# Two mixers' last steps in another order: packing, table loads, value products, gating and sums

## The chip, the cores and the metric

The program runs on one core of one Trainium2 chip, in one launch. The metric is the device time in microseconds (us), lower is better. The core has five engines with a queue of instructions each: PE (TensorE, products and transposes), ACT (ScalarE, functions of a table that is loaded first), DVE (VectorE, elementwise work and sums), POOL (GpSimd) and SP (SyncE, which here only issues weight transfers). An engine runs its queue in the order of the program text; between engines there are only semaphores. Sums and products land in eight PSUM banks (`bank[0]` to `bank[7]`).

## The reference, cut to what matters

256 tokens of 1024 values pass three blocks: a differential-attention mixer with a dense MLP, a recurrent (HGRN2) mixer with eight experts, and a third block that the change leaves alone. Both mixers end alike: heads of 128 values are normalized over their own values, laid beside the output of a small attention to 256 memory rows, and multiplied by a weight.

```
def diff_attention_mixer(h, mem, ...):            # mixer a
    q, k, v, qm = split(h @ w_in)
    o = (softmax(q1 k1 + bias) - lam * softmax(q2 k2 + bias)) @ v   # 6 heads
    o = rms_norm(o, subln_g) * (1.0 - lam_init)
    om = memory_attention(qm, mem, ...)           # 4 heads, here 2 pairs
    return concat([o, om]) @ w_out

def hgrn2_mixer(h, mem, ...):                     # mixer b
    q, fz, i, g, qm = split(h @ w_in)
    o = hgrn2_chunkwise(q, k, i, log_f)           # gated recurrence over the tokens, 6 heads
    o = rms_norm(o, out_norm_g) * silu(g)
    om = memory_attention(qm, mem, ...)
    return concat([o, om]) @ w_out
```

## The kernel before, in words

All of it is written by hand; what an engine does next is the next line of its own function, so moving a line moves the instruction.

**Weights.** Each weight comes as units of 128 x 2048 numbers into a ring of six buffers (`raw`, issued by SP). ACT rounds a unit to `w_hi` (`split_hi`, L1149), DVE forms the rest `w_lo` (`split_lo`, L1894), two buffers each; PE multiplies (`consume`, L3107): sixteen products with `w_hi`, eight with `w_lo`. A `split_hi` may run as soon as PE is through with the `w_hi` products of two units back and DVE has made that unit's `w_lo`; SP refills a raw buffer after both.

**Mixer b's projection** (`b_in`, 14 units, numbered 0 to 13 in blocks of two). Between units PE already works on the recurrence, which is a tree of seven levels and a last product over the tile (`tree_level(1)` behind unit 7, ... `tree_level(7)` behind unit 13, `tree_level(8)` later). For each level DVE multiplies queries and keys (`merge_queries`, `merge_keys`, L2082 to L2092) and keeps the level's part (`keep`, L2094), and ACT copies half of the keys into a dense tile that PE reads as weights (`pack(level)`, L1500), which waits for the keys of the level below. Once a block's two units are through, ACT copies its banks out (`leave_b`, L1488). The scores of the memory attention (L3277) need the last of these, `leave_b(6)`.

**Mixer b's end** (stage `hgrn`). PE: the scores of both memory pairs, `tree_level(8)`, the transposes of the two pairs' probabilities (`turn_probs`, L3280), the products of the tree with the values (`tree_products`, L3345, one call per tile of 128 tokens), the value products of the memory pairs (`value_products`, L3289), twelve products of zeros (`run_idle(12, 1)`, L3243), transposes of the normalized rows (`turn_mix`), product `b_out`. ACT: Silu of the gate columns, exponentials, copies of the transposes (`turned_out`, L1275), a Sqrt table load (`load_sqrt`, L1162), squares of the gated pieces, the root (`head_norm`). DVE: maxima, gating of the four pieces (L2477) mixed with sums of squares (`reduce`, L2471), the memory outputs (`value_out`, L2016), variance, reciprocal, normalization in three pieces of two heads (L2493).

**Mixer a's end** (stage `diff`). PE (L3518 to L3528): scores, transposes and value products of the last heads and of the second memory pair, `a_mems[1]`; then `run_idle(6, 0)`, `turn_mix`, product `a_out`. ACT (L1440 to L1448): exponentials, a Sqrt table load, the copies for `a_mems[1]`, the root for heads 0 to 3 (`diff_norm`). DVE: `head_scales(0, 4)` (L2336), `value_out` of head 4, `mix_lo` (L2348, the low halves of the transposed rows), then the split of the first `a_out` unit.

## Time and profile before

| | before |
|---|---|
| time, median of 3 runs | 1771.3 us (1770.91 to 1771.93) |
| the profiled execution's own time | 1769.35 us |
| its span in the trace | 1767.5 us |
| PE busy | 1734.7 us, 98% of the span |
| DVE, ACT busy | 1397.8 us (79%), 1121.2 us (63%) |
| granted PE clock, mean | 0.999 of full speed |
| HBM traffic | 297 GB/s over the span |

The span is the part of the time that the trace covers; the profiled execution spent 1.85 us around it. Busy shares are means over stages of different kinds: mixer a's end lies at about 110 to 132 us of the span, mixer b's projection at 337 to 431, its end at 431 to 452, product `b_out` from 452, the experts at about 487 to 1440. Which wait counts is read from the stage, on PE's rows first.

### The profile page before, as it was taken

Reading aid. Unit: us, or ns where it says so; the run is one execution under the profiler, and the core shown is the slowest. Engines: PE = TensorE matmul, PEld = TensorE weight load, DVE = VectorE, ACT = ScalarE, POOL = GpSimd, SP = SyncE. Lnnn points to the kernel's source line nnn. Section 1 sums busy time; section 2 is a strip of 40 time slices with the busy share of each in tenths; the row PEclk is TensorE's granted clock in tenths of the full one; section 3 lists DMA queues with packets and bytes.
Section 4 is the critical chain, followed back from the end, with each engine's and each line's share of the span. In section 5 each row is a group of like instructions: output and inputs, shape, how many; then the busy total and the mean of one; then the engine's idle time right before and its main releaser. Section 6 shows DMA issues by size and latency. Waiting matters only on the chain.

```text
span 1767.5 us, 21999 instructions
## 1 busy us (share of the span) xinstructions
PE 1734.7 (98%) x8267; PEld 1422.7 (80%) x8275; DVE 1397.8 (79%) x1224; ACT 1121.2 (63%) x1038; POOL 103.8 (6%) x146
## 2 busy tenths in 40 slices
PE   8989999999999999999999999999999999999998
PEld 6778888787778888888888888888888868878886
DVE  5657788766689888888888888888888987576555
ACT  6755444455567777777777777777777766653333
POOL 1111111110110000000000000000001010000000
PEclk9999999999999999999999999999999999999999
DMA  9727999662399999999999999999999986545550
GB/s 326 269 92 270 327 317 329 218 200 96 120 333 380 374 393 378 374 390 381 377 388 369 393 379 376 391 364 373 387 373 388 394 310 203 155 142 187 179 183 24
DMA packets 241627, 525.95 MB, mean 298 GB/s; under 512 B 16858, under 2 KB 48858, under 8 KB 241392
## 3 DMA queue, kind: packets, MB, share of 16 engines
q1 hardware_dynamic: 227856, 477.26, 74.8%
q0 software_dynamic: 13648, 47.29, 7.8%
q8 instruction: 64, 1.05, 0.2%
q14 instruction: 43, 0.35, 0.1%
q10 hardware_dynamic: 16, 0.00, 0.0%
HBM read 513.95 MB, written 10.53 MB: 297 GB/s over the span
## 4 chain that ended last, share of the span: by engine, by line
PE 91%; DVE 4%; ACT 2%; issue 2%; DMA 1%; DVEq 0%; SPq 0%; ACTq 0%
PE bank L3126 26%; PE bank L3118 26%; PE bank L3119 26%; PE bank L3168 2%; PE bank L3177 1%; PE bank L3186 1%; DVE w_lo L1901 1%; PE bank L3702 1%; ACT w_hi L1158 1%; DMA raw<-in_moe_w_down 1%; PE bank L3233 1%; PE bank L3296 1%; PE bank L3247 1%; PE bank L3144 0%; PE bank L4060 0%
## 5 line engine op out<-in xcount | busy, mean ns | idle before, releaser
L1901 DVE TENSOR_TENSOR w_lo<-raw,w_hi 128x2048 fp32r<-128x2048 f32 x453 | 1033.7, 2285 | 190.7 <-ACT w_hi L1158 179.8
L1158 ACT ACTIVATE w_hi<-raw 128x2048 fp32r<-128x2048 f32 x453 | 867.7, 1916 | 433.5 <-PE bank L3119 292.7
L3118 PE MATMUL bank<-w_hi,slot_hi 128*128 128x512 f32 x896 | 355.2, 396 | 0.0
L3119 PE MATMUL bank<-w_hi,slot_lo 128*128 128x512 f32 x896 | 349.3, 390 | 0.0
L3126 PE MATMUL bank<-w_lo,slot_hi 128*128 128x512 f32 x896 | 240.6, 390 | 1.6 <-DVE w_lo L1901 1.6
L3118 PE MATMUL bank<-w_hi,hT_hi 128*128 128x512 f32 (+1 forms) x568 | 222.8, 393 | 0.1
L3119 PE MATMUL bank<-w_hi,hT_lo 128*128 128x512 f32 (+1 forms) x568 | 219.2, 387 | 0.0
L3126 PEld LDWEIGHTS bank<-w_lo,slot_hi 128*128 128x128 f32 x896 | 167.7, 188 | 39.0 <-DVE w_lo L1901 3.9
L3118 PEld LDWEIGHTS bank<-w_hi,slot_hi 128*128 128x128 f32 x896 | 168.4, 188 | 33.3
L3119 PEld LDWEIGHTS bank<-w_hi,slot_lo 128*128 128x128 f32 x896 | 168.5, 188 | 33.2
L3118 PE MATMUL bank<-w_hi,e_hid_hi 128*128 128x512 f32 x440 | 171.3, 389 | 0.0
L3119 PE MATMUL bank<-w_hi,e_hid_lo 128*128 128x512 f32 x440 | 171.2, 389 | 0.0
L3126 PE MATMUL bank<-w_lo,hT_hi 128*128 128x512 f32 (+1 forms) x568 | 140.5, 389 | 0.0
L3118 PEld LDWEIGHTS bank<-w_hi,hT_hi 128*128 128x128 f32 x568 | 106.7, 188 | 22.1 <-issue 0.6
L3119 PEld LDWEIGHTS bank<-w_hi,hT_lo 128*128 128x128 f32 x568 | 106.8, 188 | 20.6
L3126 PEld LDWEIGHTS bank<-w_lo,hT_hi 128*128 128x128 f32 x568 | 104.6, 188 | 22.4 <-issue 1.7
L3126 PE MATMUL bank<-w_lo,e_hid_hi 128*128 128x512 f32 x440 | 117.6, 389 | 0.0
L3126 PEld LDWEIGHTS bank<-w_lo,e_hid_hi 128*128 128x128 f32 x440 | 82.6, 188 | 17.2
L3119 PEld LDWEIGHTS bank<-w_hi,e_hid_lo 128*128 128x128 f32 x440 | 82.6, 188 | 17.1
L3118 PEld LDWEIGHTS bank<-w_hi,e_hid_hi 128*128 128x128 f32 x440 | 82.6, 188 | 17.1
L3118 PE MATMUL bank<-w_hi,hid_hi 128*128 128x512 f32 x208 | 81.1, 390 | 0.0
L3119 PE MATMUL bank<-w_hi,hid_lo 128*128 128x512 f32 x208 | 81.0, 389 | 0.0
(456 smaller groups left out, 1564.8 us busy)
## 6 DMA issues: line engine op xcount, KB each, us to landing
raw<-in_moe_w_gate_up SPq DMA_DIRECT2D x448, 512.0 KB, 5.9
raw<-in_moe_w_down SPq DMA_DIRECT2D x224, 512.0 KB, 5.8
raw<-in_w_ff SPq DMA_DIRECT2D x64, 512.0 KB, 4.3
work<-in_w_ada POOLq DMA_DIRECT2D x48, 512.0 KB, 6.0
raw<-in_dense_w_gate_up SPq DMA_DIRECT2D x44, 512.0 KB, 5.5
raw<-in_b_w_in SPq DMA_DIRECT2D x24, 512.0 KB, 5.3
raw<-in_w_in SPq DMA_DIRECT2D x24, 512.0 KB, 4.6
raw<-in_dense_w_down SPq DMA_DIRECT2D x22, 512.0 KB, 5.4
```

Of the source, the lines that this page charges most:

```text
L1158: act.activation(w_hi[:, g % SPLIT, 0:n], raw[:, g % RING, 0:n], ACT.Copy).then_inc(R.hi, 1)
L1901: dve.tensor_tensor(w_lo[:, g % SPLIT, 0:n], raw[:, g % RING, 0:n], f32(w_hi[:, g % SPLIT, 0:n]), ALU.subtract).then_inc(R.lo, 1)
L3118: pe.matmul(out_, hi, w_hi[:, s, c:c + w], start=(start and n == 0), stop=False, skip_group_check=True)
L3119: mm = pe.matmul(out_, lo, w_hi[:, s, c:c + w], start=False, stop=False, skip_group_check=True)
L3126: mm = pe.matmul(out_, hi, w_lo[:, s, c:c + w], start=False, stop=(stop and n == len(terms) - 1), skip_group_check=True)
L3168: pe.matmul(out_, hT_hi[:, k, t * P:(t + 1) * P], w_hi[:, s, c:c + n], start=(start and k == 4 * h), stop=False, skip_group_check=True)
L3177: mm = pe.matmul(out_, hT_lo[:, k, t * P:(t + 1) * P], w_hi[:, s, c:c + n], start=False, stop=False, skip_group_check=True)
L3186: mm = pe.matmul(out_, hT_hi[:, k, t * P:(t + 1) * P], w_lo[:, s, c:c + n], start=False, stop=(not start and k == 4 * h + 3), skip_group_c ...
L3233: mm = pe.transpose(bank[b][:, i * P:(i + 1) * P], src[:, t, k * P:(k + 1) * P], ident)
L3247: pe.matmul(bank[b][:, :], zero[:, :], con[:, 0:SEQ].bitcast(BF16), start=True, stop=True, skip_group_check=True)
L3296: mm = pe.matmul(it.values[:, c:c + it.dv], w, v, start=(n == 0), stop=(n == len(terms) - 1))
L3702: mm = pe.transpose(bank[2 * p][:, k * P:(k + 1) * P], e_hid[:, k * P:(k + 1) * P], ident)
```

## The change

It moves instructions within the queues of ACT, PE and DVE; it adds one wait and takes away six of the products of zeros. Nothing is computed differently.

- ACT, mixer a: the Sqrt table load goes behind the copies for `a_mems[1]`.
- ACT, `b_in`: the loop is written out; each `pack` from level 4 on now stands behind the next weight splits instead of ahead of them, and `pack(7)` behind the first `b_out` split and the Silu table load.
- ACT, mixer b: squares of tile 0 go between the copies of the two memory pairs, those of tile 1 behind the second, the Sqrt load last.
- DVE, mixer b: all four gatings ahead of the sums; the memory outputs behind two thirds of the normalization.
- PE, mixer a: the six products of zeros and the value products of `a_mems[1]` ahead of the transposes of head 5.
- PE, mixer b: each tile's products ahead of the transposes of a memory pair; six products of zeros instead of twelve; ahead of `b_out` a new wait for the second memory pair's output (its value products stand in bank 2, which `b_out` overwrites).

The core of the diff:

```
@@ ACT, stage diff
                 probs(5)
+                turned_out(a_mems[1], None)
                 load_sqrt()
-                turned_out(a_mems[1], None)
                 diff_norm(0, 4)
@@ ACT, stage b_in (the old loop over j is replaced)
...
+                second(9)
+                leave_b(3)
+                early_turns("b_turn", B_TURNS, "amid")
+                pack(2)
+                second(10)
+                pack(3)
+                second(11)
+                leave_b(4)
+                pack(4)
+                second(12)
+                pack(5)
+                second(13)
+                leave_b(5)
+                pack(6)
                 split_hi(ring, G["b_out"], 0)
                 act.activation(early[:, 15:16], one_row[:, 2 * N_ADA - 1:2 * N_ADA], ACT.Silu)
+                pack(7)
                 leave_b(blocks - 1)
@@ ACT, stage hgrn
-                for it in b_items:
-                    turned_out(it, None)
-                load_sqrt()
-                for n, (t, h0, m) in enumerate(out_pieces(HG_HEADS)):
+                def squared(n):
+                    t, h0, m = out_pieces(HG_HEADS)[n]
                     act.wait_ge(*at("hgrn", "gated", n))
...
+                turned_out(b_items[0], None)
+                squared(0)
+                squared(1)
+                turned_out(b_items[1], None)
+                squared(2)
+                squared(3)
+                load_sqrt()
                 head_norm("hgrn")
@@ DVE, stage hgrn
-                    if n >= 1:
-                        reduce(n - 1)
+                for n in range(3):
+                    reduce(n)
                 reduce(3).then_inc(S(), 1)
-                last_sum = S.last()
-                for it in b_items:
-                    value_out(it)
-                dve.wait_ge(*last_sum)
+                dve.wait_ge(*S.last())
...
+                    if h == 4:
+                        for it in b_items:
+                            value_out(it)
                     dve.tensor_tensor(o, o, r.unsqueeze(3).broadcast_to([P, TILES, 2, P]), ALU.mult).then_inc(S("hgrn", "normed", h // 2), 1)
@@ PE, stage diff and a_out
                 value_products(a_items[4], at("diff5", "max"))
+                run_idle(6, 0)
+                value_products(a_mems[1], None)
                 turn_probs(a_items[5], None)
-                value_products(a_mems[1], None)
...
-                run_idle(6, 0)
@@ PE, stage hgrn and b_out
+                tree_products(0)
                 turn_probs(b_items[0], None)
-                tree_products(0)
+                tree_products(1)
                 turn_probs(b_items[1], None)
-                tree_products(1)
...
-                run_idle(12, 1)
+                run_idle(6, 1)
                 for n in range(2):
                     turn_mix(n)
+                pe.wait_ge(*at(b_items[1].tag, "out"))
```

ACT's queue at the end of mixer b's projection, before. `mix<-work` is a `pack` (the shape 128x2x12x32 is level 6, 128x2x6x64 level 7), `w_hi<-raw` a weight split (of units 12, 13 and the first of `b_out`), `proj<-bank` a `leave_b`, the table load that of Silu:

```order
L1507 ACTIVATE mix<-work 128x2x24x16
L1158 ACTIVATE w_hi<-raw 128x2048
L1507 ACTIVATE mix<-work 128x2x12x32
L1158 ACTIVATE w_hi<-raw 128x2048
L1496 ACTIVATE proj<-bank,scale_of 128x512 x2
L1507 ACTIVATE mix<-work 128x2x6x64
L1158 ACTIVATE w_hi<-raw 128x2048
L1534 ACT_TABLE_LOAD
L1534 ACTIVATE early<-one_row 128x1
L1496 ACTIVATE proj<-bank,scale_of 128x512 x2
L1540 ACTIVATE proj<-proj 128x2x768
```

The same place of ACT's queue after:

```order
L1158 ACTIVATE w_hi<-raw 128x2048
L1507 ACTIVATE mix<-work 128x2x24x16
L1158 ACTIVATE w_hi<-raw 128x2048
L1496 ACTIVATE proj<-bank,scale_of 128x512 x2
L1507 ACTIVATE mix<-work 128x2x12x32
L1158 ACTIVATE w_hi<-raw 128x2048
L1547 ACT_TABLE_LOAD
L1547 ACTIVATE early<-one_row 128x1
L1507 ACTIVATE mix<-work 128x2x6x64
L1496 ACTIVATE proj<-bank,scale_of 128x512 x2
L1554 ACTIVATE proj<-proj 128x2x768
```

The split of `b_out` and the Silu load stood between `pack(7)` and the last `leave_b`; now only `pack(7)` stands behind them.

PE's queue at mixer a's end, before. L3286 are transposes of probabilities (the x3 is head 5), L3296 value products (the one from `kv` is `a_mems[1]`), L3247 the products of zeros, L3233 `turn_mix`:

```order
L3286 MATMUL bank4<-con,work 128x128 x4
L3286 MATMUL bank5<-con,work 128x128 x4
L3296 MATMUL bank3<-proj,work 128x128 x3
L3286 MATMUL bank2<-con,work 128x128 x3
L3296 MATMUL bank4<-kv,work 128x64 x8
L3247 MATMUL bank0<-con,zero 128x512 x6
L3233 MATMUL bank6<-con,mix 128x128 x4
L3233 MATMUL bank7<-con,mix 128x128 x4
```

and after:

```order
L3307 MATMUL bank4<-con,work 128x128 x4
L3307 MATMUL bank5<-con,work 128x128 x4
L3317 MATMUL bank3<-proj,work 128x128 x3
L3268 MATMUL bank0<-con,zero 128x512 x6
L3317 MATMUL bank4<-kv,work 128x64 x8
L3307 MATMUL bank2<-con,work 128x128 x3
L3254 MATMUL bank6<-con,mix 128x128 x4
L3254 MATMUL bank7<-con,mix 128x128 x4
```

Head 5's transposes went from the head of this piece to behind the zeros and the value products; `turn_mix` follows them directly.

DVE's queue at mixer b's end, before. `mix<-bank,proj` is a gating, `headsq<-proj` a sum of squares, `mix<-bank,sums` a memory output, `mix<-mix,headsq` the normalization:

```order
L2477 TENSOR_TENSOR mix<-bank,proj 128x256
L2471 TENSOR_REDUCE headsq<-proj 128x4
L2477 TENSOR_TENSOR mix<-bank,proj 128x512
L2471 TENSOR_REDUCE headsq<-proj 128x2
L2477 TENSOR_TENSOR mix<-bank,proj 128x256
L2471 TENSOR_REDUCE headsq<-proj 128x4
L2471 TENSOR_REDUCE headsq<-proj 128x2
L2031 RECIPROCAL sums<-sums 128x4
L2034 TENSOR_TENSOR mix<-bank,sums 128x2x2x64
L2031 RECIPROCAL sums<-sums 128x4
L2034 TENSOR_TENSOR mix<-bank,sums 128x2x2x64
L2486 TENSOR_SCALAR headsq<-headsq 128x12
```

and after:

```order
L2498 TENSOR_TENSOR mix<-bank,proj 128x512
L2498 TENSOR_TENSOR mix<-bank,proj 128x256
L2492 TENSOR_REDUCE headsq<-proj 128x4
L2492 TENSOR_REDUCE headsq<-proj 128x2
L2492 TENSOR_REDUCE headsq<-proj 128x4
L2492 TENSOR_REDUCE headsq<-proj 128x2
L2504 TENSOR_SCALAR headsq<-headsq 128x12
L2506 RECIPROCAL headsq<-headsq 128x12
L2514 TENSOR_TENSOR mix<-mix,headsq 128x2x256 x2
L2052 RECIPROCAL sums<-sums 128x4
L2055 TENSOR_TENSOR mix<-bank,sums 128x2x2x64
L2052 RECIPROCAL sums<-sums 128x4
```

No sum stands ahead of a gating any more, and the memory outputs went from ahead of the variance to behind the second piece of the normalization.

## Rows read from the trace of the kernel before

**Rows 1.** Page, part 1: busy time, share and instructions of the engines.

```profile
PE 1734.7 (98%) x8267; PEld 1422.7 (80%) x8275; DVE 1397.8 (79%) x1224; ACT 1121.2 (63%) x1038; POOL 103.8 (6%) x146
```

**Rows 2.** PE's waits over the span: waited for, total, times, longest.

```profile
PE bank L3286 <- DVE work L2012: 4.6, 2, 2.7
```

**Rows 3.** Stretches: length, busy time of each engine, PE clock, DMA share, GB/s.

```profile
380.00:430.00 50.00, 49.60 (x292) 43.49 (x291) 38.94 (x49) 21.59 (x22) 0.00 (x0) 1.00 0.44 147
430.00:452.00 22.00, 17.80 (x143) 15.32 (x142) 14.47 (x33) 16.70 (x37) 0.00 (x0) 1.00 0.01 3
452.00:464.00 12.00, 11.83 (x59) 9.85 (x58) 9.34 (x7) 6.58 (x7) 0.00 (x0) 1.00 0.54 172
110.00:124.00 14.00, 9.39 (x77) 7.88 (x76) 9.71 (x38) 9.72 (x32) 2.17 (x3) 1.00 0.00 1
...
135.00:336.00 201.00, 200.93 (x914) 165.64 (x914) 158.81 (x145) 89.07 (x93) 23.84 (x45) 1.00 0.91 313
...
600.00:1400.00 800.00, 799.62 (x3640) 661.74 (x3639) 710.74 (x399) 602.09 (x406) 22.40 (x15) 1.00 1.03 381
```

**Rows 4.** Timeline, mixer a's end: start, us, instructions [idle before <- releaser].

```profile
118.41 1.06 ACT L1282 ACTIVATE work<-bank 128x512 f32<-128x512 f32 x2
...
119.58 0.55 PE L3286 MATMUL bank<-con,work 128*128 128x128 f32 x3 [2.71 <-DVE work L2012]
119.84 1.29 DVE L2336 TENSOR_TENSOR mix<-mix,headsq 128x512 f32<-128x512 f32 x2
...
121.91 1.24 PE L3247 MATMUL bank<-con,zero 128*128 128x512 bf16 x5
...
122.99 1.04 PE L3233 MATMUL bank<-con,mix 128*128 128x128 f32 x8
...
124.39 1.29 DVE L2348 TENSOR_TENSOR hT_lo<-bank,hT_hi 128x512 fp32r<-128x512 f32 x2 [2.25 <-ACT hT_hi L1454]
...
131.49 0.65 PE L3233 MATMUL bank<-con,mix 128*128 128x128 f32 x4 [0.17 <-DVE mix L2336]
```

**Rows 5.** Timeline, end of mixer b's projection.

```profile
428.23 0.85 ACT L1507 ACTIVATE mix<-work 128x768 f32<-128x768 f32 x1 [4.01 <-DVE work L2086]
...
429.32 1.50 PE L3330 MATMUL bank<-work,mix 128*128 128x128 f32 x12
...
430.89 1.28 ACT L1534 ACT_TABLE_LOAD   x1
...
432.29 1.25 ACT L1496 ACTIVATE proj<-bank,scale_of 128x512 f32<-128x512 f32 x2
...
433.60 2.00 PE L3277 MATMUL bank<-work 64*128 64x256 f32 x16 [2.77 <-ACT proj L1496]
```

**Rows 6.** Timeline, mixer b's end.

```profile
435.98 1.15 DVE L2104 COPY_PREDICATED work<-con,bank 128x256 f32<-128x256 uint32 x4
...
438.35 1.09 PE L3286 MATMUL bank<-con,plain 128*128 128x128 f32 x8 [1.23 <-ACT plain L1268]
...
442.06 1.09 ACT L1282 ACTIVATE plain<-bank 128x512 f32<-128x512 f32 x2 [0.21 <-PE bank L3286]
...
443.17 1.28 ACT L1166 ACT_TABLE_LOAD   x1
...
445.18 0.69 DVE L2471 TENSOR_REDUCE headsq<-proj 128x4 f32<-128x512 f32 x1 [3.71 <-ACT proj L1553]
...
446.50 1.04 ACT L1553 ACTIVATE proj<-bank 128x512 f32<-128x512 f32 x2 [1.08 <-DVE mix L2477]
...
449.85 1.90 DVE L2493 TENSOR_TENSOR mix<-mix,headsq 128x512 f32<-128x512 f32 x3
```

**Rows 7.** The chain that ended last, mixer b's end: start, us, what.

```profile
444.71 3.52 PE bank L3296 x32
...
448.28 2.54 PE bank L3247 x11
...
452.32 2.09 PE bank L3168 x8
```

More of the change, by code:

```diff
@@ L1507, in pack, with second @@
                     act.activation(hgrn.packed_keys(level), hgrn.even_keys(level), ACT.Copy).then_inc(S("hgrn", "packed", level), 1)
-                for j in range(blocks):
-                    if j > 0:
-                        split_hi(ring, G["b_in"] + 2 * j + 1, 0, 4 * COLS["b_in"][j][1])
-                        if j == 3:
-                            pack(1)
-                        leave_b(j - 1)
-                        if j == 4:
-                            early_turns("b_turn", B_TURNS, "amid")
-                            pack(2)
-                        if j == 5:
-                            pack(5)
-                        if j == 6:
-                            pack(7)
-                    if j + 1 < blocks:
-                        split_hi(ring, G["b_in"] + 2 * j + 2, 0, 4 * COLS["b_in"][j + 1][1])
-                    if j == 1 and have("ada"):
-                        act.wait_ge(ada_stored, 16 * QUADS)
+                def second(u):
+                    split_hi(ring, G["b_in"] + u, 0, 4 * COLS["b_in"][u // 2][1])
@@ L1526, in _, with turned @@
+                def turned(j):
                     for h in range(2):
                         early_turns("b_turn", B_TURNS, (j, h))
-                    if j == 4:
-                        pack(3)
-                        pack(4)
-                    if j == 5:
-                        pack(6)
+                second(2)
+                second(3)
+                leave_b(0)
+                second(4)
+                if have("ada"):
+                    act.wait_ge(ada_stored, 16 * QUADS)
+                turned(1)
@@ new lines, in _ @@
+                second(5)
+                leave_b(1)
+                second(6)
+                turned(2)
+                second(7)
+                pack(1)
+                leave_b(2)
+                second(8)
+                turned(3)
+                second(9)
[7 more added lines that the diff above has]
+                pack(4)
```

## The prediction

> **What bounds the kernel now.** I read the page's busy times first: PE is busy 98% of the span [rows 1], so what a reordering can give is what PE waits. The waits of PE come next. One row stands out, two waits of 2.7 us at most for the DVE rows of mixer a's probabilities, 4.6 us together [rows 2]. Then the stretches [rows 3], which say where PE has room: it fills 49.60 of 50 us at the end of mixer b's projection, 200.93 of 201 in the dense block and 799.62 of 800 in the experts, but 9.39 of 14 at mixer a's end (110 to 124) and 17.80 of 22 at mixer b's (430 to 452). So 4.6 and 4.2 us of idle PE are the most that the two ends hold, and the products of zeros, which count as busy, come on top. The timelines then show who is late there. In mixer a PE waits 2.71 us ahead of head 5's transposes at 119.58, and later DVE stands 2.25 us ahead of the low halves at 124.39 [rows 4]. In mixer b PE waits 2.77 us ahead of the memory scores at 433.60 for ACT's last copy out of the banks [rows 5], 1.23 us for the exponentials at 438.35, and behind its value products it fills time with zeros, since the normalization at 449.85 comes late; DVE itself stood 3.71 us for squares at 445.18 [rows 6, 7]. All times below are on this trace's clock.
>
> **Packing behind the splits (projection b).** PE is through with the last unit at 429.32, where level 7 begins, and with level 7 at 433.60 - 2.77 = 430.83 [rows 5]. ACT could copy the banks out from 429.4. It does so at 432.29, because it takes pack 7 (428.23 to 429.08), the first `b_out` split (until 430.89) and the Silu load (1.28) first. Moved ahead, split and load cost 1.8 + 1.4 = 3.2 us, and ACT stood idle for 4.01 us ahead of pack 7, so they are hidden there. Their input is there too: the last unit's 24 products take at most 6.3 us at the rate of eight in 2.09 [rows 7], so PE left the unit before it by 423.0. Then pack 7 ends at 429.1 even if DVE's keys come no earlier, and the copy runs 429.4 to 430.7 (1.25), the scores start at 430.85. That is the whole wait, 2.75 us. If the split could not run ahead, only the load's 1.4 us would be gained; 2.77 is the most. The earlier packs and splits lie beside a PE that does not wait there [rows 3]: I count nothing for them.
>
> **Mixer b's end.** Everything behind the scores moves by 2.75. DVE's keep of level 7 ends at 437.13 - 2.75 = 434.4, and PE is through with level 8 at 438.35 - 1.23 - 2.75 = 434.4 [rows 6], so the first tile's products, now first, need not wait, and cover the exponentials. From 438.35 to the value products at 444.71 the four groups (two transposes, two tiles' products) took 6.36 us [rows 6, 7]. The stretch's idle time, 4.20 us, is 2.77 + 1.23 and 0.20 more [rows 3]; without that 0.20 and a start-up behind two waits they should take 5.8 to 6.2. I take 5.9: value products at 440.3. These take 3.52, until 443.8. Six of the eleven recorded zeros at 2.54 / 11 = 0.23 each [rows 7] end at 445.2. In before, the product `b_out` began 1.5 us behind the zeros (450.82 to 452.32); it begins at 446.7, 5.6 us earlier.
>
> Does the normalization come in time? The last transposes end at 440.3; ACT copies (1.09), squares tile 1 (1.04), loads Sqrt (1.28 and some 0.12 until the next copy, as in rows 6) and takes the root: 444.05; DVE's reciprocal ends at 444.3, its first third (1.90 / 3 = 0.63 [rows 6]) at 444.95, 0.25 ahead of PE. DVE's gatings and sums of tile 0 lie beside the copies, those of tile 1 beside the load. The added wait: behind two thirds (445.6) DVE writes the two memory outputs, each half a third in size and with a small reciprocal, so under 0.63 each: done by 446.8. What is queued behind the wait is the product that would start at 446.7 anyway; 0 to 0.1 us. Bounds for this end with the scores: 5.0 (groups as slow as before, root as late as PE) to 5.9.
>
> **Mixer a's end.** Copies in place of the load: they start where the load stood, 118.41 - 1.4 = 117.0, and end at 118.07. PE is free from 119.58 - 2.71 = 116.87 [rows 4]; the zeros (1.24) now lie in that wait, until 118.1; the value products (half of the 32 in 3.52) until 119.9, head 5's transposes (0.55) until 120.4. `turn_mix` needs the first half of DVE's row at 119.84, ready at 120.5, or up to 0.15 later since the load now ends right ahead of the root. So 120.6 instead of 122.99, and ACT's high halves follow 2.4 us earlier. DVE takes their low halves next; it was free at 124.39 - 2.25 = 122.14 and is now 0.1 later: 122.25, **2.15 us** earlier. From there DVE's row is what PE waits for (0.17 us at 131.49), so that PE's own 2.4 does not count. Bounds: 1.9 to 2.25.
>
> **A rule about the table load.** The loads took 1.28 us here, and the next instruction began about 0.1 behind (430.89, 443.17). The Trainium skill (ScalarE: Activation LUTs, What ACT_TABLE_LOAD costs) adds a drain of about 1.38 us to each switch, 2.66 in all. It speaks against putting either load just ahead of its root; the trace shows no such drain. It is a rival below.
>
> **Sum.** 2.15 + 5.6 = 7.75 us. On the profiled execution: 1769.35 - 7.75 = 1761.6, span 1759.75. That execution lay 1.95 us under the median, whose own runs spread by 1.0; from the median, 1771.3 - 7.75 = 1763.55, rounded 1763.5. What lies behind both ends keeps the lead: PE fills the dense block and the experts.
>
> **The rivals.**
> - *A load holds its engine longer than its row.* If each Sqrt load kept ACT 1.4 us longer (as much again as its row), the normalization in b would start at 445.7 and PE turn at 446.3 instead of 445.2, 1.1 us lost; in a the root would come 1.25 later, leaving 0.9. Sum 5.4, time 1765.9. Against: the rows just named. The skill's drain is this rival.
> - *The reordering of ACT does not free the last copy* (the split or the load still comes behind pack 7 in time, or the copy waits for something else). The scores stay late: 2.75 lost, 1766.3. For: nothing in the trace shows ACT running the split this early. Against: 4.01 us of idle.
> - *Transfers take over.* In the experts the DMA share is 1.03 at 381 GB/s [rows 3], so there is little to spare, and if the transfers, not PE, set the pace there, the 5.6 us of mixer b are waited away: 1769.15, no difference that can be measured. Against: PE waits 0.38 us in those 800, which it would not if the transfers led; and the buffers come free earlier as well.
> - *The clock falls (slower).* Six zeros fewer ahead of `turn_mix` in b, and in a none directly ahead of it. If PE's granted clock fell from 2.4 to 1.2 GHz for the following product, its work would take twice as long: the 11.83 us of work in 452 to 464 [rows 3] would cost 11.8 more, 1763.5 + 11.8 = 1775.3. It makes the kernel slower from 7.75 us of work at the low level on. Against: the clock reads 1.00 in both stretches that hold waits of 2.7 us now, and the new order leaves shorter gaps. The Trainium skill (TensorE: Matmul & The Clock Gate, Part 1) has the array at half rate unless activity releases it; the rows show activity on both sides.
>
> **How the numbers follow.** Forecast 0.74; load 0.07; ACT not freed 0.08; transfers 0.06; clock 0.04; 0.01 left for the rest. Below 0.2% (3.5 us) nothing can be told from no change. Faster: the first three, 0.89, less 0.02 for losses that add up: 0.87. Same: transfers and those, 0.09. Slower: 0.04. The range: at best 2.25 + 5.9 = 8.15 and the runs' spread, 1762.2, and a little lower, 1761.8, since no row shows the groups back to back; at worst, among the cases that it should hold, ACT not freed (1766.3) with the spread, 1767.3.
>
> **What would show it.** Right: PE's wait ahead of the scores under 0.3 us, with the last `leave_b` directly behind pack 7; no PE wait ahead of the first tile's products; `b_out`'s first product 5 to 6 us nearer to the end of `b_in` plus scores than now; in mixer a the low halves directly behind DVE's head 4, and zeros in the former 2.71 us wait; the same busy share in the experts. Wrong: a PE wait for DVE's normalization or the new `out` wait of more than 0.5 us, a clock under 1.00 in `a_out` or `b_out`, or PE waits for splits in the experts.

## The result, and the profile after

| | before | after |
|---|---|---|
| time, median of 4 runs each | 1771.62 us (1770.91 to 1772.13) | 1761.45 us (1760.16 to 1761.82) |
| ratio, 95% interval | | 0.9944 [0.9932, 0.9955] |
| the profiled execution's own time | 1769.35 us | 1761.39 us |
| its span | 1767.5 us | 1759.6 us |

The change gains 10.2 us, 0.56%. The prediction had 1763.5 us and 1761.8 to 1767.3: the direction is right, the gain is 2.4 us larger than forecast, and the time lies 0.35 us below the range. Two more sets of runs put the gain at 8.9 us (1771.19 to 1762.31, ratio 0.9948 [0.9935, 0.9962]) and 9.8 us (1771.90 to 1762.09, 0.9944 [0.9930, 0.9958]); these two medians lie inside the range, so the 0.35 us are less than a repetition moves, while the gain is larger than 7.75 us in all three. Two executions far off all others, 6462 us of the kernel before and 2178 us of one variant, with mean clocks of 0.39 and 0.75 of full speed, are left out of the medians below.

The places of the change first. Line numbers are up to 21 higher than in the kernel before. First the busy line of the page [rows 1]:

```profile
PE 1733.2 (99%) x8269; PEld 1420.8 (81%) x8269; DVE 1398.1 (79%) x1224; ACT 1121.9 (64%) x1038; POOL 104.4 (6%) x146
```

PE's waits for the rows of probabilities, in total, times, longest [rows 2]:

```profile
PE bank L3307 <- DVE work L2033: 1.9, 1, 1.9
```

And two stretches with the columns of [rows 3], mixer b's end moved with the stage:

```profile
426.00:443.00 17.00, 16.84 (x141) 15.10 (x139) 13.07 (x28) 14.21 (x35) 0.00 (x0) 1.00 0.01 1
...
598.00:1398.00 800.00, 798.64 (x3636) 660.21 (x3635) 710.67 (x399) 601.27 (x405) 22.76 (x15) 1.00 1.02 381
```

One of the two waits is gone (4.6 us in two before), and at mixer b's end PE fills 16.84 of 17 us (before, 17.80 of 22). Some rows of the timeline of mixer a's end after the change (start, us, instruction, idle before and its releaser), which answer [rows 4]:

```profile
111.95 0.55 PE L3307 MATMUL bank<-con,work 128*128 128x128 f32 x3 [1.85 <-DVE work L2033]
...
115.22 1.46 PE L3268 MATMUL bank<-con,zero 128*128 128x512 bf16 x6
115.41 1.06 ACT L1282 ACTIVATE work<-bank 128x512 f32<-128x512 f32 x2
116.49 1.28 ACT L1166 ACT_TABLE_LOAD   x1
116.52 2.00 PE L3317 MATMUL bank<-kv,work 128*128 128x64 f32 x16
117.89 0.19 ACT L1293 ACTIVATE headsq<-headsq 128x8 f32<-128x8 f32 x1
...
119.10 1.26 PE L3254 MATMUL bank<-con,mix 128*128 128x128 f32 x8 [0.24 <-DVE mix L2357]
...
120.68 1.29 DVE L2369 TENSOR_TENSOR hT_lo<-bank,hT_hi 128x512 fp32r<-128x512 f32 x2
...
127.78 0.66 PE L3254 MATMUL bank<-con,mix 128*128 128x128 f32 x4 [0.30 <-DVE mix L2357]
```

Zeros and value products stand where PE waited, and DVE takes the low halves at 120.68 without idle time. And rows of mixer b's, which answer [rows 5, 6]:

```profile
425.83 1.27 ACT L1496 ACTIVATE proj<-bank,scale_of 128x512 f32<-128x512 f32 x2 [2.75 <-PE bank L3147]
427.15 2.00 PE L3298 MATMUL bank<-work 64*128 64x256 f32 x16
...
436.81 1.08 ACT L1282 ACTIVATE plain<-bank 128x512 f32<-128x512 f32 x2 [0.62 <-PE bank L3307]
...
438.68 1.28 ACT L1166 ACT_TABLE_LOAD   x1
440.08 0.20 ACT L1289 ACTIVATE headsq<-headsq 128x12 f32<-128x12 f32 x1
440.13 1.46 PE L3268 MATMUL bank<-con,zero 128*128 128x512 bf16 x6
...
441.42 1.49 PE L3261 MATMUL bank<-con,mix 128*128 128x128 f32 x12
...
443.09 2.09 PE L3189 MATMUL bank<-w_hi,hT_hi 128*128 128x512 f32 x8 [0.17 <-DVE mix L2055]
```

ACT now waits for PE's banks (2.75), not PE for ACT.

Absolute times hide what a stage gains, since each carries what came before. So I use distances between four marks on PE's rows: H, head 3's transposes (the first group of three, 113.44 before); M, the third group of mixed rows (`turn_mix(2)`, 131.49 before); S, the scores; O, `b_out`'s first product. H in the kernel before is this row:

```profile
113.44 0.55 PE L3286 MATMUL bank<-con,work 128*128 128x128 f32 x3 [1.85 <-DVE work L2012]
```

| distance, us | before | after | gain | forecast |
|---|---|---|---|---|
| start to H | 113.44 | 111.95 | 1.49 | none |
| H to M, mixer a's end | 18.05 | 15.83 | 2.22 | 2.15 |
| M to S, dense block and projection b | 302.11 | 299.37 | 2.74 | 2.75 |
| S to O, mixer b's end | 18.72 | 15.94 | 2.78 | 2.85 |
| O to the end of the span | 1315.18 | 1316.51 | -1.33 | none |

The three terms come to 7.74 us; the forecast sum was 7.75. The rest of this pair of traces is start-up, ahead of everything that was changed, and a loss in the last three quarters. The median gained 2.4 us more than these terms. The experiments ask where those lie.

### The profile page after: what moved, and what is told of

Its sections match the earlier page's. It is cut to its first block, busy times and chain, and to the rows that moved or that the text cites. A ratio compares the mean times of both kernels' runs of the same rounds, so it can differ in the third digit from the quotient of the medians.

```text
span 1759.6 us, 21996 instructions
## 1 busy us (share of the span) xinstructions
PE 1733.2 (99%) x8269; PEld 1420.8 (81%) x8269; DVE 1398.1 (79%) x1224; ACT 1121.9 (64%) x1038; POOL 104.4 (6%) x146
## 4 chain that ended last, share of the span: by engine, by line
PE 93%; DVE 4%; ACT 1%; DMA 1%; issue 1%; SPq 0%; DVEq 0%; ACTq 0%
PE bank L3139 26%; PE bank L3147 26%; PE bank L3140 26%; PE bank L3189 2%; PE bank L3198 1%; PE bank L3207 1%; PE bank L3724 1%; DVE w_lo L1922 1%; DMA raw<-in_moe_w_down 1%; ACT w_hi L1158 1%; PE bank L3254 1%; PE bank L3351 1%; PE bank L3298 0%; PE bank L3165 0%; PE bank L4082 0%
```

## The experiments

"The mean clock" is that of TensorE over one execution; every timed run has one. All times are medians; the kernel before has its own runs beside each call (1771.19, 1771.58, 1771.06, 1771.90 us).

### Both kernels once more

No edit.

> The unchanged kernel before, for a second profiled execution. The first one ended at 1769.35 us, 2 us under the median of the timed runs, and its start-up stretch was 1.49 us longer than that of the changed kernel, ahead of everything that was changed. Theory of scatter: start-up (first instruction to the first transposes of the dense-attention stage) and the experts' stage vary by 1 to 1.5 us from execution to execution, both ways, whatever the kernel; then this trace shows the marks of the two mixers' ends at the same distances as before within 0.1 us (mixer a's end from 113.4 to 131.5: 18.05 us; scores to b_out's first product: 18.72 us), but start-up or experts off by 0.5 us or more, and the execution ends anywhere from 1769 to 1772.5. Rival, a fixed offset: the profiled execution is always some 2 us shorter than the timed ones: ends at 1769.4 within 0.3 again, with the same start-up.

Measured: 1771.55 us (1769.10 to 1775.44), ratio to before 1.000 [0.999, 1.0011]; the profiled execution 1772.78 us. The granted clock is what differs. Stretches of this second trace of the kernel before at mixer a's end and mixer b's (length, PE busy, clock, DMA share, GB/s):

```profile
116.00:118.00 2.00, 1.22 (x11) 0.96 0.00 0
118.00:124.00 6.00, 6.00 (x24) 0.50 0.00 0
124.00:126.00 2.00, 2.00 (x9) 0.83 0.06 12
...
434.00:436.00 2.00, 0.64 (x4) 0.82 0.00 0
436.00:438.00 2.00, 2.00 (x12) 0.50 0.00 0
```

And its PE timeline at mixer a's end:

```profile
116.78 0.55 PE L3286 MATMUL bank<-con,work 128*128 128x128 f32 x3 [2.70 <-DVE work L2012]
117.16 2.89 PE L3296 MATMUL bank<-kv,work 128*128 128x64 f32 x16
119.84 2.77 PE L3247 MATMUL bank<-con,zero 128*128 128x512 bf16 x6
122.40 1.92 PE L3233 MATMUL bank<-con,mix 128*128 128x128 f32 x8
```

PE waits the same 2.70 us as in the first trace, then works at 0.50, the lower of its two levels (1.2 of 2.4 GHz): the mixed rows' eight transposes take 1.92 us instead of 1.04 [rows 4]. H to M is 20.84 us, 2.79 more; S to O is 19.41, 0.69 more, since part of the slower scores lies under the exponentials; and with a third fall, at 404 to 408 us, the way from the tree's level 3 to its level 4 takes 1.6 us more (M to S is 303.87). Start-up, on the other hand, was 2.79 us shorter (H at 110.65). The runs fall apart by mean clock: those at 0.997 mostly took 1769 to 1771 us, those at 0.995 1771 to 1775. The scatter theory holds for start-up; for the mixers' ends it was wrong. The fixed offset is out. The Trainium skill (TensorE: Matmul & The Clock Gate, Part 1) says of the products that run at the low rate at a kernel's start that "it's run-variable"; these traces show the same of falls inside a kernel, H to M being 18.05 us in one execution of the same program and 20.84 in the other.

> The changed kernel, for a second profiled execution beside the second one of the kernel before. Theory of scatter: the three gains (2.22, 2.74 and 2.78 us at the marks) stay within 0.1 us, start-up differs from the first trace by 0.3 to 1.5 us, the loss of 0.92 us in the experts is another number; the timed difference to the kernel before is 7.7 us plus or minus 2. Rival, the experts give back a part of the lead every time (the buffers come free earlier, the transfers don't follow): the experts' stage is again 0.7 to 1.1 us longer than in the kernel before. Second rival, the change itself saves some 2 us more than its three places show (10 us in timed runs): 9.5 us or more again, with a place in the trace that neither I nor the first pair of traces named.

Measured: 1762.31 us (1758.98 to 1763.08). The trace has 15.83, 299.33 and 15.94 us again, the clock 1.00 at both ends, and O to the end 1315.47, so the loss behind O does not come with the change (the kernel before has 1315.18 and 1316.23).

### One part alone

Mixer a's part: the lines of the diff under "ACT, stage diff" and "PE, stage diff and a_out".

```
                 probs(5)
+                turned_out(a_mems[1], None)
                 load_sqrt()
-                turned_out(a_mems[1], None)
...
+                run_idle(6, 0)
+                value_products(a_mems[1], None)
                 turn_probs(a_items[5], None)
-                value_products(a_mems[1], None)
...
-                run_idle(6, 0)
```

> Mixer a's part of the change alone. Theory: the low halves come 2.2 us earlier and all later marks too, so 2.2 us less than the kernel before on the same chip (about 1769.3); scores in mixer b 2.2 us earlier than in the kernel before once start-up is taken off, distance scores to b_out's product unchanged (18.72 us). Rival, experts give a part back: 1.3 us or less.

Packing: the lines under "ACT, stage b_in", all of them, nothing else.

```
...
                 split_hi(ring, G["b_out"], 0)
                 act.activation(early[:, 15:16], ...)
+                pack(7)
                 leave_b(blocks - 1)
```

> Only ACT's new order in mixer b's projection. Theory: the scores start 2.74 us earlier, counted from a mark in the middle of the projection, and with the old order behind them everything follows: 2.7 us less than the kernel before (about 1768.8), distance scores to b_out's product still 18.7 us. Rival, the two parts of mixer b need each other: DVE or ACT is late behind the earlier scores and the distance to b_out's product grows by 0.5 us or more, 2.2 us or less in all.

Mixer b's end: the lines under "ACT, stage hgrn", "DVE, stage hgrn" and "PE, stage hgrn and b_out".

```
                 tree_level(LEVELS + 1)
+                tree_products(0)
                 turn_probs(b_items[0], None)
-                tree_products(0)
...
-                run_idle(12, 1)
+                run_idle(6, 1)
...
```

> Mixer b's end without the new order of packing (ACT's squares, DVE's gatings and outputs, PE's order and six zeros fewer, on the old projection). Theory: distance from the scores to b_out's first product 15.94 us at full clock (18.72 before), so 2.8 us less; the wait ahead of the scores stays 2.77 us and the clock may still fall behind it, and mixer a's wait stays as well, so the timed median is 2.5 to 3.2 us under the kernel before (about 1768.4). Where the clock falls, the scores take 3.5 us instead of 2.0, and now nothing behind them waits for exponentials, so up to 1.6 us instead of 0.7 is lost. Rival: without the earlier packing the exponentials or the keys of level 8 come too late for the first tile's products: 17.0 us or more at full clock.

| alone | time, us | gain in the median | ratio | H to M | M to S | S to O |
|---|---|---|---|---|---|---|
| mixer a | 1766.72 | 4.47 | 0.9977 [0.9968, 0.9986] | 15.83 | 303.20 | 19.40, clock fell |
| packing | 1767.61 | 3.58 | 0.9981 [0.9972, 0.9990] | 20.77, fell | 301.02, fell | 18.74 |
| mixer b's end | 1769.88 | 1.70 | 0.9991 [0.9983, 1.0000] | 19.69, fell | 302.11 | 17.11, fell |

The sum of the three is 9.75 us, the whole gain, but it is spread otherwise than the terms and than expected (2.2, 2.7 and 2.5 to 3.2 us): mixer a's part brings twice its 2.22 us, and mixer b's end less than its 2.78. The falls noted in the last three columns say why. Wherever a long wait is left (mixer a's in the last two, the one ahead of the scores in the first and the last) the clock fell behind it in these traces; where a part took the wait away, it didn't. So I take it that each of the first two parts brings its term and the fall that went with its wait; the medians alone can't show that split, since their intervals are some 3 us wide. Mixer b's end keeps both waits, and a fall behind the scores now costs 17.11 - 15.94 = 1.17 instead of 0.69 us, since nothing covers it.

In the trace of mixer a's part M to S is 303.20 us instead of 302.11, with no fall in the projection. These rows, of PE and of DVE, stand at the projection's start:

```profile
334.26 1.06 PE L3576 MATMUL bank<-work,one_row 128*32 128x512 f32 x8 [0.80 <-DVE work L2155]
...
332.93 1.28 DVE L2155 SCALAR_TENSOR_TENSOR work<-work,column_of 128x1024 f32<-128x1024 f32 x1 [3.10 <-DMA work<-in_w_ada]
```

DVE waits 3.10 us there for a transfer (1.68 in the first trace of the kernel before, where PE doesn't wait), and PE waits for DVE. Of the 1.09 us 1.07 are lost by level 1 of the tree. So a late transfer took half of the 2.22 us back in this execution. The same row has waits of 0.17 to 0.45 us in three more traces of the old packing order, and none in the ten traces of the changed kernel and its variants.

### The waits filled, nothing moved

```
                 value_products(a_items[4], at("diff5", "max"))
+                run_idle(11, 0)
                 turn_probs(a_items[5], None)
...
                 S.stage("hgrn")
+                pe.wait_ge(block_out, B["b_in"] + 6)
+                run_idle(11, 2)
                 pe.wait_ge(block_out, B["b_in"] + 7)
```

> The kernel before, with products of zeros added inside its two long waits: eleven in mixer a ahead of head 5's transposes (wait 2.71 us) and eleven in mixer b ahead of the scores (wait 2.77 us). At full clock eleven take 2.4 us, so nothing on the path moves. In the second trace of the kernel before the granted clock fell to half in both places, behind exactly these waits: from head 5's transposes to the third of the mixed rows' transposes 14.71 us instead of 11.91 (2.80 more), from the scores to b_out's first product 19.41 instead of 18.72 (0.69 more). Theory: idle PE brings the fall, and the reordering's timed gain beyond 7.75 us is this fall gone. Then the filled kernel keeps 1.00 in both stretches, its distances are 18.05 and 18.72 us, and its median is 1.5 to 3 us under that of the kernel before, with none of the changed order in it; executions with a mean clock of 0.995 are gone. Rival: the fall belongs to the places or to chance and not to the idle time: the clock still falls there in some executions and the median is within 0.7 us of the kernel before, or later by what the zeros add (up to 0.5 us).

Measured: 1769.13 us (1767.61 to 1770.76), 2.45 under the kernel before, ratio 0.9987 [0.9978, 0.9995]. PE's timeline of mixer a's end in this kernel:

```profile
115.05 2.54 PE L3247 MATMUL bank<-con,zero 128*128 128x512 bf16 x11
117.92 0.55 PE L3286 MATMUL bank<-con,work 128*128 128x128 f32 x3 [0.33 <-DVE work L2012]
```

A stretch behind it (length, PE busy, clock, DMA share, GB/s), which reads 0.50 in the second trace of before:

```profile
120.00:122.00 2.00, 2.00 (x15) 1.00 0.00 0
```

And its scores, at full clock and without a wait (2.77 us before, [rows 5]):

```profile
433.83 2.00 PE L3277 MATMUL bank<-work 64*128 64x256 f32 x16
```

H to M is 18.05 us and S to O 18.73, as in the first trace of before: nothing on the path moved. The clock holds at both ends, no execution is at 0.995 or below (nine of the 23 beside it are), and that alone is worth 2.45 us (0.9 to 3.9 by the interval). With 7.74 from the order this makes 10.2; the three sets of runs gave 8.9 to 10.2. Idle PE is shown as the cause of the falls at these two places. A wait's length alone does not decide, though: ahead of H PE waits 1.84 or 1.85 us in all 17 traces of this document, and no fall comes within 7 us of it. M to S is 304.00 us here; a fall in projection b is left, and a wait of 0.31 us at its start.

### The third place

In 6 of the 14 traces of kernels with and without the change the clock also fell in projection b, behind 24 products one column wide (L3342 before). PE doesn't wait there; it counts as busy. The edit on the changed kernel takes them in three groups, two of them between the wide products ahead of level 3 (and adds one wait for DVE ahead of the first):

```
-            def tree_diagonal():
+            def tree_diagonal(third):
...
-                    for h in range(HG_HEADS):
+                for n in range(4 * third, 4 * third + 4):
...
+                                    (lambda: tree_diagonal(1)) if (j, h) == (4, 1) else None,
+                                    (lambda: tree_diagonal(0)) if (j, h) == (4, 1) else None)
```

> The changed kernel with one thing more: mixer b's 24 products that are one column wide (the diagonal of the recurrence, 2.74 us in one piece behind level 3) taken in three groups of eight: between the two tiles' w_hi products of unit 9, between its w_hi and w_lo products, and behind level 3. In four of ten traces so far, of kernels with and without the change, the clock reads 0.5 for a stretch right behind these 24 products, and the distance from mixer a's end to the scores is 1.5 to 1.9 us longer there than where it doesn't. Theory: that piece brings the fall as the long waits do, and what still spreads the changed kernel's executions from 1759 to 1763 us is mostly this. Then the clock reads 1.00 at that place, the distance from the third of mixer a's mixed-row transposes to the scores is 299.4 to 299.8 us, and the median is 1 to 2 us under the changed kernel's 1761.5 to 1762.3, with a mean clock of 0.998 or more in every execution. Rival: the fall stays, in about every second execution, and so does the median within 0.5 us. Second rival: three starts cost more than one (0.2 us each) or DVE's step for the diagonal comes later and PE waits at level 4: distance 300.2 us or more.

> The changed kernel with the 24 narrow products in three groups once more, beside the changed kernel on the same chip. Theory: no fall behind them: distance from the third group of mixed rows to the scores 299.4 us, mean clock 0.998 to 0.999 throughout; median 0.7 to 1.5 us under the changed kernel's of the same call. Rival: the first trace had it by luck (so had 8 of 14 with the products in one piece): 301 us, and the same median within 0.5 us.

> The changed kernel again, to be compared with the one with three groups. Theory: gain over the kernel before 9 to 10.5 us in the median; in the trace 15.83 and 15.94 us at the two ends at full clock in every case, and in the projection either 299.4 us (no fall) or 300.9 to 301.0 (fall behind the 24 narrow products); where its mean clock is 0.997 or 0.998 the execution takes 1 to 2 us more than at 0.999. Rival: the clock falls at the two ends too, with distances of 16.5 us or more.

Measured: three groups 1760.43 us (1759.55 to 1762.45; 0.9944 [0.9931, 0.9957]) and 1759.92 (1758.77 to 1761.16; 0.9932 [0.9919, 0.9946]); the changed kernel beside the second 1762.09. PE's timeline there in the changed kernel:

```profile
397.36 2.74 PE L3363 MATMUL bank<-con,proj 128*128 128x1 f32 x24
399.96 0.51 PE L3139 MATMUL bank<-w_hi,hT_hi 128*128 128x512 f32 x1
400.69 0.63 PE L3139 MATMUL bank<-w_hi,hT_hi 128*128 128x512 f32 x1
```

A stretch there, with the same columns as above:

```profile
400.00:402.00 2.00, 2.00 (x7) 0.57 0.03 11
```

PE's timeline with three groups, on the same chip:

```profile
392.41 0.95 PE L3364 MATMUL bank<-con,proj 128*128 128x1 f32 x8
...
395.15 0.95 PE L3364 MATMUL bank<-con,proj 128*128 128x1 f32 x8
...
399.23 0.95 PE L3364 MATMUL bank<-con,proj 128*128 128x1 f32 x8
```

And a stretch behind them:

```profile
400.00:402.00 2.00, 2.00 (x11) 1.00 0.01 3
```

A wide product takes 0.63 us behind the one piece, 0.39 at full clock. M to S is 300.85 us with the fall and 299.41 and 299.43 in the two traces with groups. Of their ten timed executions nine have a mean clock of 0.999 and one 0.998; of 14 of the changed kernel four have 0.999. Two or three traces without a fall could be luck; the mean clocks make that unlikely. In the median this version lies 2.2 us under the changed kernel on the same chip (the first time 1.0 to 1.9, against the changed kernel's runs in other calls). With five runs each, which overlap (1758.77 to 1761.16 and 1760.06 to 1763.10), and with two variants below at 1759.9 us without the groups, that gain is likely but not shown.

> The kernel before, in its old order, with zeros in its two long waits (eleven each, as before) and the 24 products one column wide in three groups of eight as well. Theory: the median of the kernel before lies above its first traced execution because the clock falls at these three places in most executions (2.8, 1.65 and 0.7 us in the traces that show it); with all three covered no execution loses them: mean clock 0.998 or 0.999 in every execution, the trace shows 18.05 us from head 3's transposes to the third group of mixed rows, 302.1 to 302.4 from there to the scores and 18.7 from the scores to b_out, and the median is 1768 to 1769, 2.5 to 3.5 us under the kernel before and below that with zeros alone (1769.1). Rival: the rest of the spread is start-up and the experts: the median stays at 1769.1 within 0.4 us and the executions spread from 1767.5 to 1771 as with the zeros alone.

The edit is that of the two sections above, on the old order. Measured: 1771.11 us (1768.21 to 1771.68), ratio 0.9990 [0.9981, 0.9999]; the mean clock is 0.999 in ten of eleven executions (0.997 or 0.998 in all eleven with the zeros alone), so the falls are gone, but the median is 2.0 us above that with zeros alone (on another chip). What it lost at full clock lies in M to S, 304.70 us instead of 302.11. ACT's packs in its timeline:

```profile
414.05 0.85 ACT L1507 ACTIVATE mix<-work 128x768 f32<-128x768 f32 x1 [6.01 <-DVE work L2086]
421.85 0.84 ACT L1507 ACTIVATE mix<-work 128x768 f32<-128x768 f32 x1 [5.16 <-DVE work L2086]
429.65 0.84 ACT L1507 ACTIVATE mix<-work 128x768 f32<-128x768 f32 x1 [4.00 <-DVE work L2086]
```

The same in the kernel before, whose third stands in [rows 5]:

```profile
412.62 0.85 ACT L1507 ACTIVATE mix<-work 128x768 f32<-128x768 f32 x1 [6.00 <-DVE work L2086]
420.42 0.84 ACT L1507 ACTIVATE mix<-work 128x768 f32<-128x768 f32 x1 [5.15 <-DVE work L2086]
```

In the old order pack, split, DVE's low half, keep, keys and the next pack form one loop of 7.80 us between ACT and DVE. In all six traces of the old order the scores come 20.96 to 20.98 us behind the first of these packs, so the loop sets their time. Here that pack comes 283.74 us behind M, not 281.13. Of these 2.6 us 0.7 are lost by level 1, with a wait of 0.45 us at the projection's start as in mixer a's part alone. For the rest I take it that the loop starts later because two groups of narrow products now stand ahead of level 3. From there PE is held by it (waits of 0.25 and 0.29 us ahead of levels 6 and 7). The new order, which takes the splits ahead of the packs, lost nothing by the same edit. So this run doesn't answer what it was for by its median; it shows that with no fall at all executions still spread over 3.5 us, five at 1768.2 to 1769.5 and six at 1771.1 to 1771.7. Start-up can do that, since H lies between 110.36 and 113.44 us over the traces; the wait for the transfer and the stretch behind O (1315.08 to 1317.84 us over the traces) vary as well, and with one trace of this kernel the shares stay open.

### The ends of the changed kernel, edit by edit

```
                 probs(5)
-                turned_out(a_mems[1], None)
                 load_sqrt()
+                turned_out(a_mems[1], None)
```

> The changed kernel with ACT's old order in mixer a: the Sqrt load ahead of the copies for the memory pair. Theory: copies come 1.4 us later (load 1.28 and 0.1), PE's zeros end with a wait of about 1.3 us for them, value products, head 5's transposes and the mixed rows' transposes follow 1.3 us later, the root is where it was. Distance from head 3's transposes (the first group of three) to the third group of mixed rows 16.9 to 17.3 us instead of 15.83 at full clock; the time 1.1 to 1.5 us above the changed kernel, more where the clock falls behind the wait. Rival: DVE's normalization, ready at the same time as before, binds alone and PE's order is enough: 15.83 to 16.1 us.

Measured: 1764.03 us (1759.90 to 1765.69), ratio to before 0.9957 [0.9943, 0.9972]. PE's timeline:

```profile
116.53 2.00 PE L3317 MATMUL bank<-kv,work 128*128 128x64 f32 x16 [1.36 <-ACT work L1282]
...
118.71 1.91 PE L3254 MATMUL bank<-con,mix 128*128 128x128 f32 x8
```

Its stretches there:

```profile
118.00:120.00 2.00, 2.00 (x15) 0.67 0.00 0
120.00:122.00 2.00, 2.00 (x6) 0.50 0.05 12
```

The wait of 1.36 us is there, the mixed rows begin 8.28 us behind H instead of 7.15, and the clock falls as well: H to M 17.61. PE's order alone isn't enough. The trace shows it, not the time: the traced execution itself took 1760.68 us, with an early H (110.43), and the interval overlaps that of the changed kernel.

```
                 squared(1)
+                load_sqrt()
                 turned_out(b_items[1], None)
...
                 squared(3)
-                load_sqrt()
```

> The changed kernel with mixer b's Sqrt load between the squares of tile 0 and the copies of the second memory pair, where ACT stood 0.62 us. Theory, ACT's work from the first copies to the root is one chain without slack but these 0.62 us: the load fills them and pushes the copies and the squares of tile 1 by 0.75 us, the root comes 0.1 to 0.5 us later than now; value products of the second pair wait 0.2 us; distance from the scores to the mixed rows' transposes 14.4 to 14.8 us instead of 14.27. Rival, a load right ahead of the root costs more than its 1.28 us (as the rule of a drain at each switch has it): then the root comes 0.5 us or more earlier with the load away from it, and the distance falls under 14.2 us, the rest hidden by PE's zeros (14.17 without them).

Measured: 1759.86 us (1759.25 to 1760.44), ratio 0.9936 [0.9923, 0.9949]. ACT's rows:

```profile
434.55 1.28 ACT L1166 ACT_TABLE_LOAD   x1
435.85 0.20 ACT L1166 ACTIVATE early<-one_row 128x1 f32<-128x1 f32 x1
...
438.80 0.21 ACT L1289 ACTIVATE headsq<-headsq 128x12 f32<-128x12 f32 x1 [1.01 <-DVE headsq L2504]
```

Moved away from the root the load makes the root later, 438.80 - 425.51 = 13.29 us behind S against 440.08 - 427.15 = 12.93, and the mixed rows come at 14.69. A drain of the size that the Trainium skill (ScalarE: Activation LUTs, What ACT_TABLE_LOAD costs) gives, about 1.38 us with each switch, doesn't appear: the next instruction starts 0.02 us behind the load's end. None of the five timed executions was over 1760.5; the trace has no fall in the projection. S to O is 16.36 us, 0.42 longer than in the changed kernel, and H, at 110.36, the earliest of all traces. Both the early H and the projection without a fall lie ahead of the edit, so I take the time as luck; that wasn't tried further.

```
-                run_idle(6, 1)
                 for n in range(2):
                     turn_mix(n)
```

> The changed kernel with none of the six products of zeros ahead of the transposes in mixer b. What binds there in the changed kernel is by its chain of waits ACT's copies, squares, Sqrt load and root, then DVE. Theory: the zeros cost nothing and give nothing: PE waits 1.2 us for the normalization instead, transposes start at the same distance from the scores (14.27 us) within 0.15, 1.00 stays the clock, time within 0.5 us of the changed kernel. Rival, the zeros keep the clock up: it falls in some executions in b_out, by the full-clock and half-clock rows of the kernel before 1 to 3 us are lost, in b_out's first products. Second rival, PE's zeros are what binds: 0.2 us or more is gained at full clock.

```
                 value_products(a_items[4], at("diff5", "max"))
-                run_idle(6, 0)
...
-                run_idle(6, 1)
```

> The changed kernel without any of the products of zeros at the two mixers' ends (six in each). Theory: they are off the path; PE waits some 1.3 us ahead of the value products in mixer a and 1.0 ahead of the transposes in mixer b instead, distances 15.83 and 15.9 us within 0.1. Is a wait of 1.3 us enough to bring the clock down as the 2.7 us waits of the kernel before do? Theory: no; 1.00 in both stretches, median within 0.7 us of the changed kernel. Rival: yes; the clock falls behind mixer a's wait in some executions, by the rows of the kernel before 2.8 us longer there, mean clocks of 0.997 or less become usual, and the median is 1 to 3 us above the changed kernel's.

```
                 dve.wait_ge(*S.last())
                 dve.tensor_scalar(headsq[:, :], ...)
+                value_out(b_items[0])
                 dve.wait_ge(*at("hgrn", "head deviation"))
...
                     if h == 4:
-                        for it in b_items:
-                            value_out(it)
+                        value_out(b_items[1])
```

> The changed kernel with the first memory pair's output in mixer b taken between the variance and the reciprocal, where DVE stood 0.67 us for the root; the second stays behind two thirds of the normalization. In the changed kernel PE waits 0.17 us (its loads 0.34) for the second output ahead of b_out. Theory: the first output (0.17 + 0.42 us) fits into the idle time, the second is done 0.55 us earlier, the wait goes, b_out's first product comes 0.15 us nearer to the scores (15.8 instead of 15.94 us); in the time no more than 0.2 us, which can't be told. Rival: the output doesn't fit and pushes the reciprocal by 0.1 to 0.3 us: distance 16.0 us or more.

Measured: 1759.89 us (0.9941 [0.9928, 0.9954]), 1762.49 (0.9950 [0.9937, 0.9963]) and 1762.84 (0.9946 [0.9933, 0.9960]); none can be told from the changed kernel. Without zeros in b the mixed rows begin 14.17 us behind S instead of 14.27: PE waits 1.03 us for DVE's normalization, so ACT's chain with the load binds there and the zeros cost 0.1. Without any zeros both ends keep 1.00 in the one trace (PE waits 1.13 us in mixer a); whether they do in every execution is not shown. With the first output early S to O is 15.94, not the 15.8 expected, and this is the row of `b_out`'s first product:

```profile
445.56 0.94 PE L3189 MATMUL bank<-w_hi,hT_hi 128*128 128x512 f32 x3 [0.17 <-DVE mix L2514]
```

The 0.17 us stand ahead of this product in every kernel, under the name of an output, of the normalization or, before, of ACT's high halves. They aren't the price of the new wait; that is nothing: with the second output done 0.68 us ahead of this product (0.14 in the changed kernel) it comes no earlier.

## Why the prediction was right and where it failed

- **Mixer a's term**: right, 2.22 for 2.15. The load ends 0.1 us ahead of the root, and the root comes 5.94 us behind H, 5.92 before, so its new place costs nothing. Undone, it costs what was said (the wait of 1.36).
- **Packing**: right, 2.74 for 2.75. The split and the load run in ACT's idle time, and the scores have no wait.
- **Mixer b's end**: right, 2.78 for 2.85. The sum had the normalization 0.25 us ahead of PE; it is 0.1 (14.17 us behind S without the zeros, 14.27 with them), and the new wait costs 0 of the 0 to 0.1.
- **Load rival**: out, by the rows of both loads. **ACT not freed**: out. **Transfers**: out; behind O the traces of both kernels lie between 1315.2 and 1316.5, the 1.33 us of the first pair among them. The one transfer that did take time back is another, the one that DVE waits for at the start of projection b: 1.09 us in the trace of mixer a's part.
- **The clock rival**: the mechanism is real, the sign was the wrong way round. The step that failed is "Against: the clock reads 1.00 in both stretches that hold waits of 2.7 us now". That was one execution, and an unusual one: its mean clock is 0.999, while the 86 others behind these medians whose clock is on record read 0.994 to 0.998, 84 of them 0.997 or less. So falls behind the waits stood in the sum at nothing, and the rival looked for them in the kernel after instead of in the one before. Three of four traces in which mixer a still has its wait of 2.7 us show the clock falling behind it, and three of four with the wait ahead of the scores.
- **From the trace to the median**: this carried that error into the number. "That execution lay 1.95 us under the median" was taken as a constant and the sum set off from the median. The offset was in large part the clock: falls that the timed executions had and the traced one hadn't, behind just the waits that the change takes away. The filled kernel sizes it at 2.45 us (0.9 to 3.9); 7.75 + 2.45 = 10.2 from 1771.3 gives 1761.1, against medians of 1761.45, 1762.31 and 1762.09. The lower bound of 1761.8 allowed for spread, not for that.

What stays open: why the same wait brings the fall in one execution and not in another, what makes start-up vary by 3 us, and what makes the transfer at the projection's start late.

## What to carry to other kernels

A long wait of PE can cost more than its length, because the products behind it may run at half clock; one trace at full clock doesn't say that it never happens, so look at the mean clock of the timed runs or at a second trace. When a trace lies off the median, ask what the other executions contain, and whether the change removes it, ahead of adding a sum to either. Filling a wait with products of zeros, with nothing moved, tells the clock's share from the order's.

## What the runs showed of the hardware

- The clock fell from 1.00 to 0.50 behind PE waits of 2.70, 2.71, 2.78, 2.50 and 1.36 us in the traces above, not behind each of that length (2.71 and 2.77 us in the first trace of the kernel before), and stayed at 1.00 at both ends in the two traces with the long waits filled with zeros. It never fell behind the 1.85 us ahead of H.
- It also fell with PE counted as busy, behind 24 products one column wide in 2.74 us; in three groups of 0.95 us it didn't, in three traces, and the mean clock was 0.999 in 19 of 21 executions.
- An ACT table load took 1.28 us at each place, and behind each Sqrt load the next instruction started within 0.02 us.
